# Sixty-four instead of twenty-four of the sample's second-layer u rows are interleaved with the last v rows of the second prompt tile

## What was changed

The first 64, no longer 24, u gathers of tile 3 alternate with the last 64, no longer 24, v gathers of tile 2; the other 64, no longer 104, follow as a block. Front 2 is laid out to end 40 entries earlier (444 entries become 404). Because the last v gather of tile 2 stands 40 entries later in the list and the first of tile 4's u gathers stands where it stood, the stretch of front 3 is 166 entries instead of 206. The same gathers are made and the same arithmetic is done.

```diff
+HALF = P // 2
...
-    ORDER += rows("u", _t, (P - HEAD) * _l, P) + rows("v", _t, 0, HEAD) + mixed(rows("v", _t, HEAD, P), rows("u", _t + 1, 0, P - HEAD))
+    ORDER += rows("u", _t, HALF * _l, P) + rows("v", _t, 0, HEAD) + mixed(rows("v", _t, HEAD, P), rows("u", _t + 1, 0, P - HEAD))
...
-        ORDER += rows("v", _t + 2, 0, HEAD) + mixed(rows("v", _t + 2, HEAD, P), rows("u", _t + 3, 0, P - HEAD))
+        ORDER += rows("v", _t + 2, 0, HALF) + mixed(rows("v", _t + 2, HALF, P), rows("u", _t + 3, 0, HALF))
...
-SPAN = ((0, 0), (0, AT["u", T0[1] * P]), (RES_OF[0] + 1, AT["v", 2 * P] + HEAD - 16), (RES_OF[2] + 1, AT["u", T0[3] * P]))
+SPAN = ((0, 0), (0, AT["u", T0[1] * P]), (RES_OF[0] + 1, AT["v", 2 * P] + HALF - 16), (RES_OF[2] + 1, AT["u", T0[3] * P]))
```

## What the kernel has to compute

```python
def run_trunk(x, ...):
    for l in range(DEPTH):
        ...                                   # norm, z = h @ w_in, pooling, gMLP, attention
        x = x + gt1 * y                       # y = [...] @ w_out
        h2 = rmsnorm(x, g_norm[l, 1]) * (1 + sc2) + sh2
        x = x + gt2 * peer_ffn(h2, w_pq[l], sub_keys[l], u_tab[l], v_tab[l])

def peer_ffn(h, ...):
    ...                                       # q = h @ w_pq, scores, two top-16, eidx and gate: (n, 128)
    a = jnp.einsum('tkd,td->tk', u_tab[ei], hx)
    w = gt * jax.nn.gelu(a, approximate=False)
    return jnp.einsum('tk,tkd->td', w, v_tab[ei])
```

## Where the time went without the edit

| | before |
|---|---|
| time, median of 3 (lowest to highest) | 2723.51 us (2714.43 to 2723.84) |
| the profiled execution: its own time / its span | 2724.07 us / 2722.2 us |
| PE, DVE, ACT, POOL busy, share of the span | 50%, 53%, 10%, 54% |
| gathers (q0): bytes, share of 16 DMA engines | 805.40 MB, 77.6% |
| other loads (q1): bytes, share | 161.25 MB, 15.6% |
| mean moved | 356 GB/s |

### Its profile

How to read it: one execution, slowest core, us unless ns; L and a number is a source line. 1 busy time by engine, 2 the same in 40 slices (tenths; PEclk the granted TensorE clock), 3 DMA queues, 4 the chain that set the end, 5 groups by cost and what they waited for, 6 DMA issues and landing times.

```text
span 2722.2 us, 22101 instructions
## 1 busy us (share of the span) xinstructions
PE 1356.6 (50%) x7726; PEld 757.2 (28%) x7726; DVE 1432.1 (53%) x3182; ACT 275.3 (10%) x601; POOL 1466.5 (54%) x1542
## 2 busy tenths in 40 slices
PE   3977383786423253445565367687420023333554
PEld 1746272552113231223311056564100000000111
DVE  1226759858558764346250369846867764443000
ACT  1322032210000111000000023210000000000000
POOL 0000435547666556665666655546666666666664
PEclk7989685898656666767776678799655565565676
DMA  7897688999999999999999999899899999999997
GB/s 284 353 320 318 247 310 345 351 369 382 365 378 367 388 364 370 363 407 397 402 346 363 365 344 405 302 366 352 327 383 382 367 367 364 373 369 368 359 360 300
DMA packets 265893, 969.15 MB, mean 356 GB/s; under 512 B 38036, under 2 KB 40084, under 8 KB 262456
## 3 DMA queue, kind: packets, MB, share of 16 engines
q0 software_dynamic: 221184, 805.40, 77.6%
q1 hardware_dynamic: 42256, 161.25, 15.6%
q10 hardware_dynamic: 2344, 1.09, 0.2%
HBM read 962.36 MB, written 5.27 MB: 355 GB/s over the span
## 4 chain that ended last, share of the span: by engine, by line
PE 19%; issue 19%; DVE 18%; POOL 18%; another core or an unknown queue 15%; DMA 6%; ACT 3%; ACTq 1%; SPq 0%; POOLq 0%; DVEq 0%
POOL ring L380 12%; DVE ring L674 11%; POOL ring L375 6%; PE ps L1279 5%; PE ps L1074 4%; DMA ring<-in_v,eV 3%; PE ps L1116 3%; DMA ring<-in_u,eU 2%; PE ps L978 1%; PE ps L1254 1%; ACTq L405 1%; PE ps L990 1%; ACT L392 1%; DMA wada<-in_wada 1%
## 5 line engine op out<-in xcount | busy, mean ns | idle before, releaser
L674 DVE CUSTOM_DVE_ANT_0 ring<-ring,ps 128x1024 f32<-128x1024 f32 x768 | 907.1, 1218 | 513.8 <-DMA ring<-in_u,eU 339.9
L375 POOL DMA_INDIRECT ring<-in_u,eU x768 | 723.7, 942 | 782.3 <-DVE mods L631 230.9
L380 POOL DMA_INDIRECT ring<-in_v,eV x768 | 738.5, 962 | 394.8 <-issue 206.1
L1074 PE MATMUL ps<-ring,Wd 128*32 128x512 f32 x3072 | 579.4, 888 | 693.9 <-DMA ring<-in_v,eV 637.0
L1074 PEld LDWEIGHTS ps<-ring,Wd 128*32 128x32 f32 x3072 | 118.2, 140 | 1088.2 <-issue 1083.8
L1116 PE MATMUL ps<-h,wring 128*128 128x128 f32 (+1 forms) x768 | 154.4, 365 | 127.5 <-issue 77.4
L1279 PE MATMUL ps<-h,wring 128*128 128x128 f32 (+1 forms) x1024 | 197.2, 348 | 23.2 <-DVE h L726 15.9
L1279 PEld LDWEIGHTS ps<-h,wring 128*128 128x128 f32 x1024 | 167.0, 205 | 77.6 <-issue 54.9
L1116 PEld LDWEIGHTS ps<-h,wring 128*128 128x128 f32 x768 | 134.8, 218 | 145.6 <-issue 113.0
L866 DVE MAX8 sv<-sc 128x8 f32<-128x128 f32 x192 | 50.1, 289 | 176.4 <-ACT sc L387 123.8
L692 DVE SCALAR_TENSOR_TENSOR x<-ps,mods,x 128x128 f32<-128x128 f32 x32 | 8.6, 343 | 219.0 <-PE ps L1082 218.9
(11 more groups left out here) (157 smaller groups left out, 1105.4 us busy)
## 6 DMA issues: line engine op xcount, KB each, us to landing
wada<-in_wada SPq DMA_DIRECT2D x24, 2048.0 KB, 12.9
wring<-in_win SPq DMA_DIRECT2D x72, 512.0 KB
wring<-in_wpq SPq DMA_DIRECT2D x64, 576.0 KB
wring<-in_wout SPq DMA_DIRECT2D x32, 512.0 KB
ring<-in_u,eU POOLq DMA_INDIRECT x768
ring<-in_v,eV POOLq DMA_INDIRECT x768
wring<-in_ckT SPq DMA_DIRECT2D x8, 512.0 KB
wring<-in_cv SPq DMA_DIRECT2D x8, 512.0 KB
```

Of the source, the lines that this page charges most:

```text
L375: g.indirect_dma_start(ring[p % NR][:], None, a["u"], bass.IndirectOffsetOnAxis(ap=eU[t % 3][:, i:i + 1], axis=0)).then_inc(ld_r[p % NR], 16)
L380: g.indirect_dma_start(ring[p % NR][:], None, a["v"], bass.IndirectOffsetOnAxis(ap=eV[t % 3][:, tok:tok + 1], axis=0)).then_inc(ld_r[p % N ...
L674: nc.vector.tensor_tensor_reduce(ring[p % NR][:], ring[p % NR][:], ps[:, 0:2, :].rearrange("p b d -> p (b d)"), 1.0, 0.0, ALU.mult, ALU.ad ...
L1074: ins = mm(ps[QUAD * q:QUAD * q + QUAD, 2 + half, :], Wd[:, QUAD * q + c, :], ring[at4[q] % NR][:, half * 512:(half + 1) * 512], start=(c ...
```

## Forecast, written ahead of the run

It took the kernel as bound by its gathers for most of its length (77.6% of the DMA span). Losses of 14 and some 8 us, less about 10 given back, net 12 us lost: 2735 us, likely between 2708 and 2760.

## On the chip

Slower: a run takes 1.2% more time than it did.

| | before | after |
|---|---|---|
| time, median (lowest to highest; runs) | 2723.67 us (2714.43 to 2729.67; 10) | 2758.58 us (2746.21 to 2762.11; 9) |
| ratio to before, 95% interval | | 1.0121 (1.0103 to 1.0139) |
| the profiled execution: its own time / its span | 2724.07 / 2722.2 us | 2766.79 / 2764.9 us |
| front 3, from the output of tile 2 to tile 5's experts | 375.5 us | 366.9 us |

The change makes the kernel 35 us slower. The profiled execution is 8 us above the median of its kernel, so the traces differ by 43 us where the medians differ by 35.

The account below looks back on a forecast made before the run.

Parts of the forecast that it names:

- the price of the smaller cover: Front 3, unchanged work under 166 instead of 206 gathers: 14 us lost in query steps, some 8 us in later parts.
- the output projection and the choice of experts: Later parts of front 3: they get tighter in the same way as the query steps, some 8 us lost, an estimate.
- the gathers themselves cost the same 55 us of DMA where they go: Tile 2's v stretch, DMA at 0.97: the 40 moved u gathers take as much DMA time there, 55 us.
- What pays is front 3: its work is unchanged and its cover shrinks: Front 3: the loss falls here, with the same work under 166 instead of 206 gathers.
- 0.9 us in each of 16 steps: Front 3's query steps: TensorE needs 5.7 us against 4.8 of DMA and becomes the bound, 14 us lost.
- the relieved u block gives back about 10: Tile 3's u block: with 40 dot products moved out, GpSimd's waits there ease and about 10 us return.
- Front 2, over 404 instead of 444 gathers, should still fit: Front 2, laid out to end 40 entries earlier: still fits under its gathers; no loss was charged.
- both idle places close, 2703 us: Strongest opposing case: 40 fewer dot products free front 3's chain, closing idle DMA at tile 3's u block end and v stretch.

## Review

### Why the loss came, and came larger than forecast

The direction was right and the size was not: the prediction said 12 us lost, and 35 us were lost (ratio 1.0121, 1.0103 to 1.0139).

The main cause: the prompt's second-layer front (front 3), the dense work between the output of the last first-layer tile and the choice of experts for the second-layer prompt, takes about as long with 166 gathers over it as with 206, 367 us against 375. The 40 gathers that the change moved ahead of it are no longer hidden under it, so its start moved by 54 us in the traces, and only 9 us of that came back by its end; everything behind waits for that end. DMA then idles under the front, 62 us instead of 30. Laying that front over 166 entries in the old order, with no gather moved, gave the same loss (ratio 1.0115, 1.0088 to 1.0143).

The step that failed is the price of the smaller cover. The prediction let the front shrink with its gathers wherever it saw no engine fill: it charged 14 us for the query steps and 8 for the output projection and the choice of experts, and had the block of u gathers give back 10. The front in three stretches, up to its first query product, the query and score products, and the choice of experts, shows what each lost. Before (busy us of PE, PEld, which is TensorE's weight loading, DVE, ACT and POOL, with the number of instructions; those of POOL are the gathers):

```profile
1577.51:1784.36 206.85, 138.69 (x674) 116.04 (x674) 164.23 (x291) 60.32 (x110) 106.97 (x113) 0.78 0.92 353
1784.36:1872.08 87.72, 87.09 (x500) 62.56 (x504) 42.83 (x230) 12.81 (x46) 42.83 (x46) 0.98 0.93 353
1872.08:1953.03 80.95, 35.17 (x226) 8.08 (x225) 68.70 (x191) 1.34 (x5) 53.84 (x50) 0.74 0.89 323
```

After:

```profile
1631.94:1833.96 202.02, 140.36 (x737) 113.00 (x738) 118.20 (x211) 60.42 (x110) 85.75 (x91) 0.81 0.85 317
1833.96:1918.47 84.51, 83.88 (x468) 62.07 (x472) 42.75 (x230) 12.81 (x46) 33.71 (x36) 0.97 0.82 301
1918.47:1998.80 80.33, 30.34 (x194) 7.16 (x193) 68.56 (x191) 1.34 (x5) 47.50 (x45) 0.71 0.78 279
```

At 1.375 us for a gather, the first stretch has 22 gathers fewer, 30 us of transfers, and is 5 us shorter: 25 us lost, where on balance a gain was forecast. The second has 10 fewer and lost 10.5 us, the third 5 fewer and lost 6.

Point by point:

- "the gathers themselves cost the same 55 us of DMA where they go": right. The front started 54.4 us later in the trace, and DMA stood at 0.97 in the stretch that took the gathers in, so they were not free there.
- "What pays is front 3: its work is unchanged and its cover shrinks": right, and it is the whole loss. But the front shrank by 9 us, not by most of the 55. The term should have been 55 us less what the front gives back; the trace before already held the warning, since DMA idled 8% of the front and no engine was full through it.
- "0.9 us in each of 16 steps", 14 us for the query and score products: near the 10.5 us lost there, but TensorE did not become the bound, it was the bound already, busy for 87.09 of 87.72 us before and for 83.88 of 84.51 after. The stretch therefore kept most of its length, 5.5 us a step before and 5.3 after, where 5.7 was forecast; that the size came near is in part luck. With half of the v product of the sample's second-layer tile left out, the changed kernel had a ratio of 1.0090 (1.0057 to 1.0123), 8 us less than with all of it, within intervals that overlap: such a collision is a part of the loss at most.
- "the relieved u block gives back about 10": this did not come; it is the term that was furthest off. VectorE had 46 us less to do over the front, and GpSimd's waits for a slot went from 120 to 155 us. The prediction read GpSimd's wait for dot products as VectorE being full. The dot products were late because VectorE was held at a step of the front ahead of them in its program: waiting for ScalarE at the norm of queries and keys it stood 16.0 us before and 16.7 after, and fewer dot products did not shorten that.
- "Front 2, over 404 instead of 444 gathers, should still fit": right. The sample's second-layer dense work, laid out tighter alone, gave a ratio of 1.0011 (0.9995 to 1.0027).
- "both idle places close, 2703 us", the way to the other side: the opposite happened; the DMA share of the first place, the end of the u block, went from 0.71 to 0.62.

The section "Roofline" of the page Perfetto Trace Analysis in the Trainium skill says that a kernel whose matmul and HBM utilization are both low is bound by latency, by stalls and dependencies. The trace agrees only in part: over the front TensorE is busy 255 of 367 us, VectorE 230, and DMA 0.83 of the time, so none is full, but none is low either, and in the query and score products TensorE alone is full. That the front is bound by its own chain rests on the run that laid it over 166 entries in the old order.

What stays open is how the 367 us divide among the front's links. Leaving out half of its input and query projections, 49 us of TensorE's busy time in the trace, shortened it by 23 us, 17 of them in the query and score products, and brought the ratio to 1.0040 (1.0018 to 1.0062). Leaving out half of the input projection alone showed 25 us in one trace, 10 of them at a norm ahead of the projection, and no gain in the times (1.0127, 1.0093 to 1.0162). Such a wait at the front's first norm makes one trace's front differ by some 10 us from another's with the same work, and what releases it is not known. Taking work from the attention or from the choice of experts was not tried.

### What to carry to other kernels

When independent transfers are laid over a dependent chain, first ask which of the two sets the length of the stretch: a chain keeps most of its length when transfers are taken from it (here 9 to 12 us came back of the 55 us that 40 transfers take), and each transfer taken away costs its full time somewhere else. Work that can be fetched early is worth most where it can still cover the chain; moved to a stretch that is already full of transfers (a share of 0.97 here), it delays the chain's start. A wait for an engine's result is not proof that this engine is full; look at what stands ahead of that result in its program.

### What the runs showed that was not expected

With 46 us of VectorE's work gone from a 375 us stretch, the stretch became 9 us shorter, and with the sample's second-layer u gathers not interleaved at all, 230 gathers over the front, it became 11 us longer at a DMA share of 0.93 and the kernel 6 us faster (ratio 0.9978, 0.9966 to 0.9991). To one side 40 gathers cost 35 us, to the other 24 gathers gain 6; a reading of this, not tested, is that the kernel before stands near the point where the chain and the transfers are equally long.
